# Two rearrangements in a two-block transformer kernel: the order of small PSUM-block matmuls, and the engine of one 8x256 copy

**Profiler page.** The page is one execution under the profiler, slowest core; times in us unless marked ns, Lnnn a source line. Parts: engine busy times, 40 slices in busy tenths (PEclk is TensorE's granted clock), DMA queues, the critical chain, the costliest instruction groups (busy, mean ns, idle before and its releaser), DMA issues.

```text
span 1035.5 us, 18959 instructions
## 1 busy us (share of the span) xinstructions
PE 1022.6 (99%) x8010; PEld 916.3 (88%) x8010; DVE 731.0 (71%) x1070; ACT 655.2 (63%) x911; POOL 11.3 (1%) x15
## 2 busy tenths in 40 slices
PE   9999999999999999999999999999999999999997
PEld 7899887888989999988999998888799999988875
DVE  5775688775656888765566758977875556599686
ACT  7687667554465565644466678667755667676683
POOL 0000000000000000000000000100000000001000
PEclk9999999999999999999999999999999999999999
DMA  8852454476557555566554533423665455344231
GB/s 292 305 187 82 144 167 151 151 230 204 177 155 229 185 163 189 196 214 194 169 156 127 171 128 122 132 95 104 188 201 165 138 157 163 103 142 144 84 102 63
DMA packets 97429, 167.52 MB, mean 162 GB/s; under 512 B 6912, under 2 KB 32256, under 8 KB 96832
## 3 DMA queue, kind: packets, MB, share of 16 engines
q1 hardware_dynamic: 95792, 159.18, 48.2%
q0 software_dynamic: 1120, 5.51, 1.5%
q10 hardware_dynamic: 432, 1.62, 0.4%
HBM read 165.23 MB, written 1.05 MB: 161 GB/s over the span
## 4 chain that ended last, share of the span: by engine, by line
PE 95%; DVE 2%; ACT 1%; issue 1%; DMA 1%; SPq 0%; DVEq 0%
PE proj L634 14%; PE proj L636 13%; PE proj L635 13%; PE proj L625 13%; PE proj L626 13%; PE proj L627 13%; PE mix L1010 1%; PE mix L955 1%; PE mix L956 1%; PE mix L670 1%; PE mix L695 1%; PE mix L678 1%; PE mix L895 1%; PE mix L905 1%; DMA raw<-in_w_mem_kv 1%
## 5 line engine op out<-in xcount | busy, mean ns | idle before, releaser
L1575 DVE TENSOR_TENSOR wlo<-raw,whi 128x1024 fp32r<-128x1024 f32 (+2 forms) x304 | 355.1, 1199 | 139.3 <-ACT whi L1098 137.5
L1098 ACT ACTIVATE whi<-raw 128x1024 fp32r<-128x1024 f32 (+2 forms) x304 | 306.0, 1038 | 147.2 <-PE proj L636 67.3
L625 PE MATMUL proj<-act_hi,whi 128*128 128x256 f32 x1064 | 303.5, 285 | 0.9 <-ACT arena L1376 0.5
L627 PE MATMUL proj<-act_hi,wlo 128*128 128x256 f32 x1064 | 300.9, 283 | 0.0
L626 PE MATMUL proj<-act_lo,whi 128*128 128x256 f32 x1064 | 300.9, 283 | 0.0
L625 PEld LDWEIGHTS proj<-act_hi,whi 128*128 128x128 f32 x1064 | 203.1, 191 | 4.0 <-ACT arena L1376 1.4
L626 PEld LDWEIGHTS proj<-act_lo,whi 128*128 128x128 f32 x1064 | 203.2, 191 | 0.9
L627 PEld LDWEIGHTS proj<-act_hi,wlo 128*128 128x128 f32 x1064 | 203.2, 191 | 0.2
L634 PE MATMUL proj<-whi,y_hi 128*128 128x512 f32 (+1 forms) x340 | 135.7, 399 | 0.2 <-DVE wlo L1575 0.2
L635 PE MATMUL proj<-wlo,y_hi 128*128 128x512 f32 (+1 forms) x340 | 132.3, 389 | 0.0
L636 PE MATMUL proj<-whi,y_lo 128*128 128x512 f32 (+1 forms) x340 | 132.2, 389 | 0.0
(11 more groups left out here) (360 smaller groups left out, 1218.3 us busy)
## 6 DMA issues: line engine op xcount, KB each, us to landing
raw<-in_w_in SPq DMA_DIRECT2D x144, 512.0 KB, 4.4
raw<-in_w_up SPq DMA_DIRECT2D x88, 256.0 KB, 4.5
raw<-in_w_out SPq DMA_DIRECT2D x32, 512.0 KB, 4.2
raw<-in_w_down SPq DMA_DIRECT2D x22, 512.0 KB, 5.4
raw<-in_w_mem_k SPq DMA_DIRECT2D x8, 512.0 KB, 4.2
raw<-in_w_o SPq DMA_DIRECT2D x8, 512.0 KB, 4.0
raw<-in_w_mem_v SPq DMA_DIRECT2D x8, 512.0 KB, 4.1
raw<-in_w_mem_kv SPq DMA_DIRECT2D x7, 512.0 KB, 6.2
```

The source lines that it names most:

```text
L625: mm(o, wh[:, i, wc], hi[:, k0 + i, :], start=begin and j % 2 == 0, stop=False, skip_group_check=True)
L627: last = mm(o, wl[:, i, wc], hi[:, k0 + i, :], start=False, stop=end, skip_group_check=True)
L1098: fn(whi[c % SPLIT][:, 0:w], raw[c % SLOTS][:, 0:w], ACT.Copy).then_inc(s.w_hi, 1)
L1575: tt(wlo[c % SPLIT][:, 0:w], raw[c % SLOTS][:, 0:w], f32(whi[c % SPLIT][:, 0:w]), ALU.subtract).then_inc(s.w_lo, 1)
```

**Starting point.**

- time, median of 3 runs: 1037.27 us (1035.35 to 1037.62)
- the profiled execution: time, span: 1037.27 us, 1035.5 us
- TensorE matmul busy: 1022.6 us, 99% of the span
- VectorE busy, ScalarE busy: 731.0 us (71%), 655.2 us (63%)
- granted TensorE clock, mean: 0.996
- chain that ended last: PE 95%, DVE 2%, ACT 1%, issue 1%, DMA 1%
- HBM traffic: 161 GB/s over the span

**Computes.**

```python
def first_block(x, mem, ...):
    h = _rmsnorm(x, g_mix[l])
    (sb_q, sb_k, sb_v, ml_q, ml_k, ml_v, ml_o, ml_i, ml_f, xa_q, gate_pre) = jnp.split(h @ w_in[l], offsets, axis=-1)
    ...
    i_pre = (ml_i + ml_b_i[l]).astype(jnp.float32).transpose(0, 2, 1)
    f_pre = (ml_f + ml_b_f[l]).astype(jnp.float32).transpose(0, 2, 1)
    h_ml = _mlstm_chunkwise(q, k, v, i_pre, f_pre)
    ...
    gates = jax.nn.sigmoid(gate_pre).reshape(bsz, seq, N_BRANCH, D_MODEL)
    ...

def _chunk_gated_recurrence(q, k, v, logf):        # second block, 8 heads, 2 layers
    def step(state, inp):
        qc, kc, vc, gc = inp
        b = jnp.cumsum(gc, axis=2)
        diff = b[:, :, :, None, :] - b[:, :, None, :, :]
        decay = jnp.exp(jnp.minimum(diff, 0.0)) * tri[:, :, None]
        A = jnp.einsum('bhtsd,bhsd->bhts', qc[:, :, :, None, :] * decay, kc)
        o = (jnp.einsum('bhts,bhsv->bhtv', A, vc)
             + jnp.einsum('bhtd,bhdv->bhtv', qc * jnp.exp(b), state))
        ...
```

**Modification.** In `products`, each `block_64` is now followed at once by the `block_32` with `n` = 1 of the same head and block, and the four `block_32` with `n` = 0 come after them all; before, the four `block_64` came first and then `block_32` with `n` = 0 and 1 in turn. The copy of the `if` result from PSUM to `ROWS[0]` leaves ScalarE's list and enters VectorE's, behind VectorE's split of the pieces up to `pieces_until("if")` and ahead of its bias addition; it signals the same semaphore.

```diff
--- before.py
+++ after.py
@@ -994,10 +994,10 @@
                         for hd in range(2):
                             for b in range(NB):
                                 block_64(hd, b)
+                                block_32(hd, b, 1)
                         for hd in range(2):
                             for b in range(NB):
-                                for n in range(2):
-                                    block_32(hd, b, n)
+                                block_32(hd, b, 0)
                     for hd in range(2):
                         h = 2 * pair + hd
                         for l in ((8, 3) if four == 0 else (4, 5, 6, 7)):
@@ -1257,8 +1257,6 @@
                 fn(y_hi[:, 4 + 2 * grp:6 + 2 * grp, :], mix[:, 0, :].rearrange("p (j t) -> p j t", t=SEQ), ACT.Copy).then_inc(s.sb_yh, 1)
 
             split_until(pieces_until("if", None))
-            act.wait_ge(*done("if", None))
-            fn(ROWS[0][0:8, :], tiles("if")[0:8, 0, :], ACT.Copy).then_inc(out_of("if", None)[0], 1)
             act.wait_ge(s.ml_if, 1)
             f = stat[:, 0:16].rearrange("p (b h) -> p b h", b=NB)[:, :, 4:8]
             l8 = stat[:, 16:24].rearrange("p (b h) -> p b h", b=NB)
@@ -1744,6 +1742,8 @@
             convolve((1,))
 
             split_until(pieces_until("if", None))
+            dve.wait_ge(*done("if", None))
+            copy(ROWS[0][0:8, :], tiles("if")[0:8, 0, :]).then_inc(out_of("if", None)[0], 1)
             IF = stat[:, 0:16].rearrange("p (b h) -> p b h", b=NB)
             dve.wait_ge(s.ml_ift, 1)
             tt(IF, mix[:, 3, 0:16].rearrange("p (b h) -> p b h", b=NB), over(rowbias[:, :], NB), ALU.add).then_inc(s.ml_if, 1)
```

**Outcome.** Slower: a run takes 0.55% more time than it did.

The change makes the kernel slower: 1041.99 us (median of 4 runs, 1041.66 to 1044.14) against 1036.9 us (median of 4, 1035.35 to 1037.62) before, a ratio of 1.0055 with a 95% interval of 1.0037 to 1.0074.

A forecast was written before the change was run, and what follows sets the result against it. The prediction took TensorE to bound the kernel before and after. Its terms, +1.0 us once for the copy and 0 for the blocks, summed to +1.0 us and 1038.3 us, a change of 0.1%, with a range of 1036.0 to 1040.4 us.

The forecast's parts named there:

- That TensorE sets the end: Whole kernel: TensorE is busy 99% of the span and 95% of the chain that ended last, so its delays reach the end.
- hardly any wait would absorb a delay: TensorE's list: a delay moves the end unless a later wait absorbs it, and hardly any wait is there.
- The term of the copy: Before the transposes: VectorE finishes the copy near 154.0 us, behind its split, so they start about 1.0 us later, once.
- The term of the blocks: Blocks in `products`: reordering adds 0, give or take 0.1 us a call, 0.8 us over 8 calls.
- let the `n` = 1 blocks hide under the `block_64`: Blocks in `products`: `n` = 1 records overlap `block_64` on other partitions, while `n` = 0 blocks lose their partner.
- The sum counted steps per group of partitions: Partitions 0 to 63: 8 records of 76 ns and 8 of 34 ns, before as after, 0.88 us.
- The strongest way to be slower: Blocks of different width don't overlap: 0.27 us a call, 2.2 us over 8, with the copy 1040.5 us; slower overall 0.22.
- The range: Whole kernel: 1036.0 to 1040.4 us; chances faster 0.08, within 0.2% 0.70, slower 0.22.

**Why the prediction was wrong.**

The prediction was 1038.3 us (1036.0 to 1040.4), no change worth telling; measured were 1041.99 us, slower by 0.55%. The main cause is the order of the blocks: with that part alone the kernel took 1041.13 us against 1037.38 us, 0.43% more (0.27 to 0.59). In each of 8 calls it makes TensorE change 7 times instead of once between 64-wide and 32-wide stationary blocks, and the stretch that holds the blocks grew from 1.56 to 2.52 us.

**That TensorE sets the end: right.** Of 8 x 0.96 = 7.7 us that were added to its list, 5.8 reached the end in the profiles of before and after, and 5.0 in that of the order alone. The remark that hardly any wait would absorb a delay was too strong: in the first pair 1.9 us were absorbed, 0.7 in each layer behind the first call, where TensorE had been waiting for VectorE anyway, and 0.5 behind the last call of the second layer.

**The term of the copy, +1.0 us: right.** VectorE came to it only after its split, TensorE stalled 0.85 us for it, and with the copy alone moved the kernel took 1038.49 us against 1037.38 us, 0.14% more (0.05 to 0.24). ScalarE indeed gained nothing by it: its wait for the bias addition grew from 2.92 to 4.66 us.

**The term of the blocks, 0 within 0.8 us: wrong.** It was 7.7 us in TensorE's list; at the end the order alone cost 3.75 us by the medians (2.8 to 6.1), and 5.0 us among executions with a mean granted clock of 0.998 or more. The step that failed is the one that let the `n` = 1 blocks hide under the `block_64` because they write other partitions. The sum counted steps per group of partitions and found as many after as before. What the runs showed in its place: blocks of different width do not run side by side, and each change of width adds a gap. A `block_64` and its `n` = 1 `block_32` took 0.44 us as a pair; in the same order, but with the `n` = 1 block padded to 64 wide as well, a pair took 0.12 us, the stretch 1.56 us, just as before, and the kernel 1036.27 us: so the count of steps, and the zero that came of it, hold for blocks of one width, and the new order would then have gained nothing either. It was not the PSUM bank, which also alternates: with both kinds of block in one bank the stretch stayed at 2.53 us. And it grows with the number of changes: 1.71 us with the four `n` = 1 blocks behind all four `block_64` (one change), 1.95 with two and two in turn (three), 2.52 in the new order (seven).

**The strongest way to be slower, 1040.5 us: the right direction, priced too low.** It said that blocks of different width don't overlap and charged the eight lone `n` = 1 steps, 0.27 us a call. Blocks that lost their neighbour did cost 0.15 us a call; but the six further changes of width cost another 0.81, at 0.12 to 0.14 us each, and these had no term. The price could have been read from the profile before. The eight records of `block_64` were put at 76 ns each, an average from their first start to the first `block_32`; by their weight loads the step is 58 ns, and what remains is a gap of 0.205 us at the single change of width. So that term of the sum was misread too.

**The range** rested on 0.1 us a call either way and ended at 1040.4 us. One change of width was already in the profile before; six more in each of 8 calls, at its 0.147 us (0.205 less the ordinary 0.058), come to an estimated 7 us, near 1045 us on top of the predicted 1038.3, less what waits absorb.

**What to carry to other kernels.**

In these traces small matmuls on different output partitions overlapped on TensorE when their stationary blocks had the same width (64 beside 64, 32 beside 32), and every change between 64 and 32 was a gap of 0.12 to 0.14 us. So order such blocks by width, or pad the narrower one to the wider (0.44 us a pair became 0.12). Before pricing a reorder, count the changes of shape that it adds and look for one such change in the profile at hand: an average over a run of equal instructions hides the gap at its end. And a small copy that TensorE waits for belongs to the engine whose list reaches it first: here VectorE came to it behind a split, and TensorE stalled 0.85 us.

**What the runs showed of the hardware.**

- A change between 64-wide and 32-wide stationary blocks costs 0.12 to 0.14 us beyond the work itself; from 64 to 32 wide the next weight load starts 0.205 us after the last one, against 58 ns within the 64-wide ones, and from 32 back to 64 wide 0.15 us after it.
- Two series of 64-wide blocks on the two halves of the output partitions run fully side by side: with both, 16 records start within 0.46 us, and 8 on one half alone take as long from the first start to the last (0.68 us, less the 0.22 of the last record). Records of 32-wide blocks on one set of partitions start 32 ns apart, alone (order with one width) or with a partner on another set (before), so a partner costs nothing there either.
- The granted clock of TensorE fell to half for some 3 us near 178 us in four of eight profiled executions. In the profile of the kernel before, TensorE had been busy for the 7 us ahead of it, and the fall cost 1.6 us. What sets it off stays open.
